# A streaming encoder step on one core: expert outputs turned from token rows to model columns, the residual added on VectorE, and two loads moved from GpSimd's queue to ScalarE's

## The chip, the cores and the metric

The kernel runs on one core of a Trainium2 chip. The metric is the device time of one execution in microseconds (us). The kernel before takes 2293.31 us in the median of three runs (2292.85, 2293.31 and 2297.24). The execution that the profiler recorded took 2292.85 us; its span, from the first to the last recorded instruction, is 2291.0 us.

In this text PE is TensorE (its weight loads are PEld), DVE is VectorE, ACT is ScalarE, POOL is GpSimd and SP is SyncE. ACT, SP and POOL can each issue DMAs; the 16 DMA engines are shared.

## The reference

One layer handles 256 prompt tokens (TP = 256) and 64 sample tokens, model width D = 2048. After attention, state space mixing and an output projection the layer ends with PEER, an expert layer over 16384 single-neuron experts. It is this part that matters here:

```python
def peer_ffn(x, w_peer_q, peer_keys, peer_u, peer_v):
    q = (xt @ w_peer_q).reshape(T, PEER_HEADS, 2, PEER_HALF)
    s = jnp.einsum('thcd,hcnd->thcn', q, peer_keys)
    ...                                   # top 16 of 128 x 128 keys for each of 8 heads, softmax gate g
    def expert_block(args):
        xb, eb, gb = args
        u = jnp.take(peer_u, eb, axis=0)
        act = jax.nn.gelu(jnp.einsum('td,thkd->thk', xb, u))
        v = jnp.take(peer_v, eb, axis=0)
        return jnp.einsum('thk,thkd->td', gb * act, v)

x = x + mix @ w_out
x = x + peer_ffn(rms_norm(x, norm2_g), w_peer_q, peer_keys, peer_u, peer_v)
```

## The kernel before

**Prompt tokens.** For the 256 prompt tokens nothing is gathered: the kernel runs all 16384 experts densely. They form 128 blocks of 128 experts, in three sections of 48, 48 and 32 blocks (`SECS`). Each section has two stretches. In the *hidden* stretch each block computes hidden = u . x for 128 experts and all 256 tokens: 16 chunks of the model width, each three matmuls (`product`, L1492 to L1494), with a 128x128 piece of the weights as the stationary operand and 256 token columns moving. ACT puts the result through gelu (L766) into `H`. In the *output* stretch each block multiplies its gated hidden values (128 experts x 256 tokens) by its 128x2048 piece of peer_v and accumulates over the section's blocks in all 8 PSUM banks (`outputs`, L1865 to L1867). Before the change the stationary operand there is a 128x128 piece of hidden values (`h_parts`) and 512 columns of weights move, so a PSUM bank holds 128 tokens x 512 model columns. At the end of a section DVE adds the banks into `acc` in SBUF (`evacuate`; L1442 is the copy of section 0).

**Split values.** All products are made of a high and a low part: high x high, high x low, low x high, hence three matmuls each. For every block of 1 MB of weights SP loads it into one of four slots of `ring` (`turn`, L399), ACT makes the high part of each quarter (`high_piece`, L502), and the low part is made by POOL (L473) up to the first section's hidden stretch, and by DVE (`low`, L863) from the first output stretch on. A quarter of `w_parts` is refilled when PE has used it. So in the output stretch a block is four quarters on PE, four 128x512 pieces on ACT and four on DVE, and ACT and DVE can be one block ahead of PE at most. For each block of the output stretch ACT also makes the high part of the hidden values (`hidden_high`, L774) and DVE gates them (`weighted`) and makes their low part (`hidden_low`); PE waits for that one (`h_lo`) before a block.

**Residual.** The layer's input to PEER, x, lies in DRAM as `x_tmp` with model columns on partitions. POOL loads it into `acc` (L480, 2 MB), and PE adds it into the PSUM banks in section 0 after the fourth output block: `residual_rows`, 64 matmuls against the identity (L1878).

**Sample tokens.** For the 64 sample tokens the chosen experts' rows are gathered: 64 indirect DMAs of peer_u rows and 64 of peer_v rows, 1 MB each, issued by POOL (L490) into three buffers, and multiplied on DVE (`gathered`, L1426 and L1431). The first of them is used at output block 6 of section 0 (`gather_at`). They need the ids, which ACT copies with four small DMAs at hidden block 46 (`sid`, L834 and L835), and the normalized sample rows `xs`, which POOL loads from `xs_tmp` (L483, two DMAs of 512 KB, semaphore `xs_in`).

**Order around the change.** Every engine runs a list written out by hand. At the end of section 0's hidden stretch (blocks 46 and 47) ACT issues the four id DMAs, then makes the first `h_parts` (L774), the four quarters of output block 0 (L502), and the last gelu. POOL ends its last low parts, waits for the ids, issues the load of `acc`, the two loads of `xs`, and then the gathers. Blocks of the output stretch of section 0 are called output blocks 0 to 47 here.

## Time and profile before

| | before |
|---|---|
| median of three runs | 2293.31 us |
| profiled execution | 2292.85 us, span 2291.0 us |
| PE busy | 2211.3 us, 97% |
| DVE busy | 1679.4 us, 73% |
| ACT busy | 1092.2 us, 48% |
| POOL busy | 577.9 us, 25% |
| DMA | 537.58 MB, mean 235 GB/s |

Three stretches of the profile matter. Up to about 700 us the projections, attention and the state space part run. Section 0's hidden stretch ends at 1116.7 us. The output stretches run from 1117.5 to 1386, from 1663.4 to 1924.6 and from 2109.9 to 2286.8 us, the hidden stretches of sections 1 and 2 between them. A matmul's duration in the profile is longer than the distance to the next one, because matmuls are pipelined; the rate is read from start to start. "Idle before" in a row is the time in which an engine had nothing to do before the instruction, and the arrow names what released it.

### The profile page before, as it was taken

The page shows a single profiled execution, that of the slowest core. Times are in us where ns is not written, and L with a number is a line of the kernel's source. Part 1 is how long each engine was busy: PE and PEld are TensorE (multiplying, and loading weights), DVE is VectorE, ACT ScalarE, POOL GpSimd, SP SyncE. Part 2 cuts the span into 40 slices and gives each one's busy share as a digit, 9 for nine tenths or more (in the row PEclk, how much of TensorE's full clock was granted, in tenths as well). Part 3 has the DMA queues.
Part 4 walks back from the last instruction along what each step waited for, and adds up shares of the span by engine and source line. Part 5 has one row for each costly group of instructions (what it writes and reads, how often), then busy time and mean ns, then how long its engine had stood idle before and what let it go on. Part 6 is the DMA issues. An engine that isn't in the chain of part 4 may idle for free.

```text
span 2291.0 us, 37337 instructions
## 1 busy us (share of the span) xinstructions
PE 2211.3 (97%) x14125; PEld 1995.1 (87%) x14125; DVE 1679.4 (73%) x2869; ACT 1092.2 (48%) x1999; POOL 577.9 (25%) x440
## 2 busy tenths in 40 slices
PE   7899999899999989999999999999999999999998
PEld 7785788778899989999988889999988888999887
DVE  8957873565374791889388898777679998778866
ACT  4234335554344545554545554444455554445554
POOL 4001320000066899457511111111101111111100
PEclk9999999999999999999999999999999999999999
DMA  6542226323343444676788898888779988888964
GB/s 230 124 116 76 83 76 198 132 74 111 149 160 133 163 157 170 204 240 219 250 352 352 353 362 312 312 329 309 297 261 357 362 351 338 311 328 309 348 216 163
DMA packets 126535, 537.58 MB, mean 235 GB/s; under 512 B 27648, under 2 KB 61872, under 8 KB 65680
## 3 DMA queue, kind: packets, MB, share of 16 engines
q1 hardware_dynamic: 61888, 358.62, 44.1%
q0 software_dynamic: 19888, 139.85, 14.8%
q10 hardware_dynamic: 44640, 37.56, 5.3%
q8 instruction: 71, 1.16, 0.2%
q14 instruction: 48, 0.39, 0.1%
HBM read 507.02 MB, written 28.38 MB: 234 GB/s over the span
## 4 chain that ended last, share of the span: by engine, by line
PE 61%; issue 19%; POOL 12%; DVE 6%; ACT 1%; DMA 0%; POOLq 0%; ACTq 0%; DVEq 0%
POOL w_parts L473 12%; PE psum L1865 10%; PE psum L1867 10%; PE psum L1866 10%; PE psum L1492 7%; PE psum L1493 7%; PE psum L1494 7%; DVE experts L863 3%; PE psum L1516 2%; DVE w_parts L863 1%; PE psum L1518 1%; PE psum L1517 1%; PE psum L1601 1%; PE psum L1600 1%; PE psum L1602 1%
## 5 line engine op out<-in xcount | busy, mean ns | idle before, releaser
L502 ACT ACTIVATE w_parts<-ring 128x512 fp32r<-128x512 f32 x1296 | 817.5, 632 | 1019.4 <-PE psum L1494 504.7
L863 DVE TENSOR_TENSOR w_parts<-ring,w_parts 128x512 fp32r<-128x512 f32 x1040 | 711.6, 696 | 425.2 <-ACT w_parts L502 420.7
L1492 PE MATMUL psum<-x_parts,w_parts 128*128 128x256 f32 (+1 forms) x2624 | 774.7, 295 | 30.2 <-POOL w_parts L473 13.6
L1493 PE MATMUL psum<-x_parts,w_parts 128*128 128x256 f32 (+1 forms) x2624 | 760.2, 290 | 0.0
L1494 PE MATMUL psum<-x_parts,w_parts 128*128 128x256 f32 (+1 forms) x2624 | 760.2, 290 | 0.0
L1492 PEld LDWEIGHTS psum<-x_parts,w_parts 128*128 128x128 f32 x2624 | 503.5, 192 | 40.4 <-issue 17.5
L1493 PEld LDWEIGHTS psum<-x_parts,w_parts 128*128 128x128 f32 x2624 | 504.1, 192 | 0.7
L1494 PEld LDWEIGHTS psum<-x_parts,w_parts 128*128 128x128 f32 x2624 | 503.7, 192 | 0.0
L473 POOL TENSOR_TENSOR w_parts<-ring,w_parts 128x512 fp32r<-128x512 f32 x256 | 358.9, 1416 | 207.1 <-ACT w_parts L502 201.7
L1865 PE MATMUL psum<-w_parts,h_parts 128*128 128x512 f32 x1024 | 398.7, 389 | 3.2 <-DVE h_parts L863 2.5
L1866 PE MATMUL psum<-w_parts,h_parts 128*128 128x512 f32 x1024 | 398.4, 389 | 0.0
L1867 PE MATMUL psum<-w_parts,h_parts 128*128 128x512 f32 x1024 | 398.4, 389 | 0.0
L1865 PEld LDWEIGHTS psum<-w_parts,h_parts 128*128 128x128 f32 x1024 | 192.2, 188 | 43.3 <-DVE w_parts L863 2.9
L1867 PEld LDWEIGHTS psum<-w_parts,h_parts 128*128 128x128 f32 x1024 | 192.2, 188 | 40.1
L1866 PEld LDWEIGHTS psum<-w_parts,h_parts 128*128 128x128 f32 x1024 | 192.2, 188 | 39.8
L863 DVE TENSOR_TENSOR experts<-experts 128x256 f32<-128x256 f32 (+10 forms) x329 | 196.2, 607 | 8.2 <-ACT experts L631 2.9
L490 POOL DMA_INDIRECT experts<-in_peer_v,experts x64 | 74.1, 1158 | 462.1 <-DVE experts L1431 377.7
L490 POOL DMA_INDIRECT experts<-in_peer_u_rows,experts x64 | 73.4, 1147 | 426.9 <-DVE experts L1426 426.0
L1431 DVE SCALAR_TENSOR_TENSOR experts<-experts 128x2048 f32<-128x2048 f32 x63 | 147.8, 2346 | 0.0
L1426 DVE SCALAR_TENSOR_TENSOR experts<-experts 128x2048 f32<-128x2048 f32 x64 | 146.3, 2286 | 0.0
L863 DVE TENSOR_TENSOR experts<-psum,experts 128x1024 f32<-128x1024 f32 (+4 forms) x130 | 107.3, 866 | 13.6 <-PE psum L1494 12.4
L1516 PE MATMUL psum<-w_parts,x_parts 128*128 128x512 f32 x192 | 84.8, 442 | 9.8 <-DVE w_parts L863 9.1
(223 smaller groups left out, 1993.7 us busy)
## 6 DMA issues: line engine op xcount, KB each, us to landing
ring<-in_peer_u SPq DMA_DIRECT2D x128, 1024.0 KB, 4.9
ring<-in_peer_v SPq DMA_DIRECT2D x128, 1024.0 KB, 5.0
ring<-in_w_in SPq DMA_DIRECT2D x32, 1024.0 KB, 5.4
ring<-in_w_out SPq DMA_DIRECT2D x16, 1024.0 KB, 4.8
ring<-in_w_pq SPq DMA_DIRECT2D x16, 1024.0 KB, 4.8
g_tmp<-experts ACTq DMA_DIRECT2D x16, 1024.0 KB, 5.9
experts<-g_tmp ACTq DMA_DIRECT2D x16, 1024.0 KB, 8.2
experts<-in_xT SPq DMA_DIRECT2D x8, 640.0 KB, 9.0
```

The lines of the kernel that those rows point to most:

```text
L473: pool.tensor_tensor(w_parts[:, q, 1, :], ring[:, k, 512 * q:512 * (q + 1)], w_parts[:, q, 0, :].bitcast(F32), ALU.subtract).then_inc(S["w ...
L490: pool.indirect_dma_start(rows[b], None, table, bass.IndirectOffsetOnAxis(ap=ids[:, k:k + 1], axis=0)).then_inc(S[f"gr{b}"], 16)
L502: act.activation(w_parts[:, q, 0, :], ring[:, b % SLOTS, 512 * q:512 * (q + 1)], ACT.Copy).then_inc(S["w_hi"], 1)
L863: return dve.tensor_tensor(out, a, b, op)
L1426: dve.scalar_tensor_tensor(row, row, 1.0, xs, ALU.mult, ALU.mult, accum_out=dots[:, k:k + 1]).then_inc(S["row_used"], 1)
L1431: dve.scalar_tensor_tensor(accs, row, coef[:, k:k + 1], accs, ALU.mult, ALU.add).then_inc(S["row_used"], 1)
L1492: pe.matmul(out, w_parts[:, q, 0, c], moving(0), start=start, stop=False)
L1493: pe.matmul(out, w_parts[:, q, 0, c], moving(1), start=False, stop=False)
L1494: return pe.matmul(out, w_parts[:, q, 1, c], moving(0), start=False, stop=stop)
L1865: pe.matmul(out, high, w_parts[:, q, 0, :], start=first, stop=False)
L1866: pe.matmul(out, high, w_parts[:, q, 1, :], start=False, stop=False)
L1867: ins = pe.matmul(out, low, w_parts[:, q, 0, :], start=False, stop=last)
```

## The change

The diff has four parts.

1. *Output matmuls.* In `outputs` the operands change places. Stationary is now a 128x128 piece of the weights (`w_parts`), moving are the 256 token columns of `h_parts`; it is the `product` of the hidden stretch. A PSUM bank holds two groups of 128 model columns x 256 tokens. Each quarter has 4 products of 3 matmuls with 256 columns where it had 2 x 3 with 512.
2. *Residual.* `residual_rows` goes. `evacuate` adds the bank to `acc` in section 0 too, where it copied.
3. *Loads.* The loads of `acc` and `xs` leave POOL. ACT issues them, with the wait for the ids (`sid`), just before the first `hidden_high` of section 0.
4. *Wait of DVE.* DVE waited for `xs_in` at the first gathered row; it now waits for it at the end of output block 1. A wait for `acc_in` stands in `evacuate`.

The last lines turn the output on the host side to the new layout; the DMAs that write it are the same.

```diff
--- before.py
+++ after.py
@@ -476,11 +476,6 @@
             low_parts(B_PQ, B_DVE)
 
             pool.wait_ge(S["sid"], 64)
-            pool.wait_ge(S["x_sv"], 16)
-            pool.dma_start(acc, io["x_tmp"][:, :, 0:TP]).then_inc(S["acc_in"], 16)
-            pool.wait_ge(S["xs_sv"], 16)
-            for half in range(2):
-                pool.dma_start(xs[64 * half:64 * half + 64, :], io["xs_tmp"]).then_inc(S["xs_in"], 16)
             pool.wait_ge(S["gs_mm"], TP // 4)
             for g in range(2 * PICKED):
                 b, k = g % 3, g % PICKED
@@ -799,6 +794,12 @@
                     act.wait_ge(S["h_lo"], SEC_AT[s])
                 for b in range(n):
                     if b == n - 1:
+                        if s == 0:
+                            act.wait_ge(S["sid"], 64)
+                            act.wait_ge(S["xs_sv"], 16)
+                            act.dma_start(acc, io["x_tmp"][:, :, 0:TP]).then_inc(S["acc_in"], 16)
+                            for half in range(2):
+                                act.dma_start(xs[64 * half:64 * half + 64, :], io["xs_tmp"]).then_inc(S["xs_in"], 16)
                         hidden_high(s, 0)
                     gates = gate_batches(b) if s == 0 else []
                     for q in range(4):
@@ -1420,8 +1421,6 @@
 
                 row, k = rows[g % 3], g % PICKED
                 dve.wait_ge(S[f"gr{g % 3}"], 16 * (g // 3 + 1))
-                if g == 0:
-                    dve.wait_ge(S["xs_in"], 32)
                 if g < PICKED:
                     dve.scalar_tensor_tensor(row, row, 1.0, xs, ALU.mult, ALU.mult, accum_out=dots[:, k:k + 1]).then_inc(S["row_used"], 1)
                 elif k == 0:
@@ -1438,10 +1437,9 @@
                 else:
                     dve.wait_ge(S["e_o"], 4 * s + p // 2 + 1)
                 a = acc[:, 2 * p:2 * p + 2, :].rearrange("p a b -> p (a b)")
-                if s == 0:
-                    dve.tensor_copy(a, bank(b)).then_inc(S["e_acc"], 1)
-                else:
-                    tt(a, bank(b), a, ALU.add).then_inc(S["e_acc"], 1)
+                if s == p == 0:
+                    dve.wait_ge(S["acc_in"], 16)
+                tt(a, bank(b), a, ALU.add).then_inc(S["e_acc"], 1)
 
             weighted(0, 0)
             for s in range(SECTIONS):
@@ -1470,6 +1468,8 @@
                     for g in gather_at(s, "v", k):
                         gathered(g)
                     low(j, 3)
+                    if s == 0 and k == 1:
+                        dve.wait_ge(S["xs_in"], 32)
                     if s == 1 and k == 4:
                         dve.wait_ge(S["gelu_s"], 1)
                         chain(tt(coef, coef, gs_, ALU.mult))
@@ -1854,29 +1854,21 @@
 
             def outputs(s, i, k, first=False, last=False):
 
+                n = SECS[s]
                 pe.wait_ge(S["h_lo"], i * 4 + (SEC_AT[s] + k + 1))
                 for q in range(4):
                     pe.wait_ge(S["v_lo"], i * 16 + (4 * (b_block(s) + k - B_DVE) + q + 1))
-                    for n in range(2):
-                        if first and q == 3:
-                            pe.wait_ge(S["h_g"], SEC_AT[s] + SECS[s] - 1 + n)
-                        out = bank((2 * q + n + 2) % 8)
-                        high, low = (h_parts[:, k % 2, p, 128 * n:128 * n + 128] for p in range(2))
-                        pe.matmul(out, high, w_parts[:, q, 0, :], start=first, stop=False)
-                        pe.matmul(out, high, w_parts[:, q, 1, :], start=False, stop=False)
-                        ins = pe.matmul(out, low, w_parts[:, q, 0, :], start=False, stop=last)
-                        if last and n == 0:
+                    for d in range(4):
+                        dd = 4 * q + d
+                        if first and dd == 12:
+                            pe.wait_ge(S["h_g"], SEC_AT[s] + n - 1)
+                        if first and dd == 14:
+                            pe.wait_ge(S["h_g"], SEC_AT[s] + n)
+                        out = psum[:, (dd // 2 + 2) % 8, TP * (dd % 2):TP * (dd % 2 + 1)]
+                        ins = product(out, q, 128 * d, lambda p: h_parts[:, k % 2, p, :], first and dd % 2 == 0, last and dd % 2 == 1)
+                        if last and d == 1:
                             ins.then_inc(S["e_o"], 1)
                     ins.then_inc(S["w_used"], 1)
-
-            def residual_rows():
-
-                pe.wait_ge(S["acc_in"], 16)
-                for q in range(4):
-                    for n in range(2):
-                        for d in range(4):
-                            pe.matmul(psum[:, (2 * q + n + 2) % 8, 128 * d:128 * d + 128], acc[:, 4 * q + d, 128 * n:128 * n + 128],
-                                      ident[:, :], start=False, stop=False)
 
             for s in range(SECTIONS):
                 n = SECS[s]
@@ -1909,8 +1901,6 @@
                     pe.wait_ge(S["e_acc"], 8 * s)
                 for k in range(SLOTS):
                     outputs(s, 0, k, first=k == 0)
-                if s == 0:
-                    residual_rows()
                 with pe.Fori(1, n // SLOTS - 1) as i:
                     for k in range(SLOTS):
                         outputs(s, i, k)
@@ -1987,5 +1977,5 @@
     st = st.reshape(2, SSM_N, 2, 2, GP).transpose(2, 3, 4, 0, 1).reshape(2, 2, 1, 1, GROUPS, SSM_N)
     kp, ks = (k[s].reshape(1, 1, -1, HEADS, 2, HD) for s in (slice(0, T_PROMPT), slice(T_PROMPT, T)))
     vp, vs = (v[s].reshape(1, 1, -1, HEADS, 2 * HD) for s in (slice(0, T_PROMPT), slice(T_PROMPT, T)))
-    y = np.ascontiguousarray(yT.reshape(P, 4, 2, COLS).transpose(2, 0, 1, 3).reshape(T_PROMPT, D))
+    y = np.ascontiguousarray(yT.transpose(2, 1, 0).reshape(T_PROMPT, D))
     return (y[None], ys[None], kp, vp, st[0, 0], st[0, 1], ks, vs, st[1, 0], st[1, 1])
```

**PE, from the last product of the hidden stretch to the first products of output block 0.** `x_parts` are the tokens, `w_parts` the weights, `h_parts` the hidden values. Before:

```order
L1492 MATMUL psum<-x_parts,w_parts 128x256
L1493 MATMUL psum<-x_parts,w_parts 128x256
L1494 MATMUL psum<-x_parts,w_parts 128x256
L1865 MATMUL psum<-w_parts,h_parts 128x512
L1866 MATMUL psum<-w_parts,h_parts 128x512
L1867 MATMUL psum<-w_parts,h_parts 128x512
```

Now:

```order
L1492 MATMUL psum<-x_parts,w_parts 128x256
L1493 MATMUL psum<-x_parts,w_parts 128x256
L1494 MATMUL psum<-x_parts,w_parts 128x256
L1492 MATMUL psum<-h_parts,w_parts 128x256
L1493 MATMUL psum<-h_parts,w_parts 128x256
L1494 MATMUL psum<-h_parts,w_parts 128x256
```

An output block is 8 such trios before and 16 now, the same shape as in the hidden stretch.

**ACT, from the gelu of hidden block 46 to the quarters of output block 0.** Before:

```order
L766 ACTIVATE experts<-psum 128x256 [waits w_used]
L834 DMA experts<-experts 64x64 [waits picks,eid]
L835 DMA experts<-experts 64x64
L834 DMA experts<-experts 64x64
L835 DMA experts<-experts 64x64
L774 ACTIVATE h_parts<-experts 128x256 [waits e_w]
L502 ACTIVATE w_parts<-ring 128x512 [waits w_used,slot0]
L502 ACTIVATE w_parts<-ring 128x512 [waits w_used] x3
```

Now (the code stands five lines higher; L800 and L802 are new):

```order
L761 ACTIVATE experts<-psum 128x256 [waits w_used]
L835 DMA experts<-experts 64x64 [waits picks,eid]
L836 DMA experts<-experts 64x64
L835 DMA experts<-experts 64x64
L836 DMA experts<-experts 64x64
L800 DMA experts<-x_tmp 128x16x256 [waits xs_sv,sid]
L802 DMA experts<-xs_tmp 64x2048 x2
L769 ACTIVATE h_parts<-experts 128x256 [waits e_w]
L497 ACTIVATE w_parts<-ring 128x512 [waits w_used,slot0]
L497 ACTIVATE w_parts<-ring 128x512 [waits w_used] x3
```

The wait for the ids' landing and three DMA issues now stand between the ids' issue and the first `h_parts`.

**DVE, output blocks 1 and 2 of section 0.** `experts` 128x256 is the gating of the hidden values, `w_parts` a quarter's low part, `h_parts` the hidden values' low part. Before:

```order
L863 TENSOR_TENSOR experts<-experts 128x256 [waits h_g]
L863 TENSOR_TENSOR w_parts<-ring,w_parts 128x512 [waits w_hi]
L863 TENSOR_TENSOR h_parts<-experts,h_parts 128x256 [waits h_hi]
L863 TENSOR_TENSOR w_parts<-ring,w_parts 128x512 [waits w_hi] x3
L863 TENSOR_TENSOR experts<-experts 128x256 [waits h_g]
L863 TENSOR_TENSOR w_parts<-ring,w_parts 128x512 [waits w_hi]
L863 TENSOR_TENSOR h_parts<-experts,h_parts 128x256 [waits h_hi]
```

Now:

```order
L864 TENSOR_TENSOR experts<-experts 128x256 [waits h_g]
L864 TENSOR_TENSOR w_parts<-ring,w_parts 128x512 [waits w_hi]
L864 TENSOR_TENSOR h_parts<-experts,h_parts 128x256 [waits h_hi]
L864 TENSOR_TENSOR w_parts<-ring,w_parts 128x512 [waits w_hi] x2
L864 TENSOR_TENSOR w_parts<-ring,w_parts 128x512 [waits w_hi,xs_in]
L864 TENSOR_TENSOR experts<-experts 128x256 [waits h_g]
L864 TENSOR_TENSOR w_parts<-ring,w_parts 128x512 [waits w_hi]
L864 TENSOR_TENSOR h_parts<-experts,h_parts 128x256 [waits h_hi]
```

The first quarter of output block 2 now waits for `xs_in`, and with it all that follows on DVE.

## Rows read from the trace of the kernel before

**Rows 1.** The page's busy times and its chain of work that ended last.

```profile
PE 2211.3 (97%) x14125; PEld 1995.1 (87%) x14125; DVE 1679.4 (73%) x2869; ACT 1092.2 (48%) x1999; POOL 577.9 (25%) x440
PE 61%; issue 19%; POOL 12%; DVE 6%; ACT 1%; DMA 0%; POOLq 0%; ACTq 0%; DVEq 0%
```

**Rows 2.** Stretches: length, PE, PEld, DVE, ACT, POOL busy, PE clock, DMA share, GB/s.

```profile
1386.00:1663.20 277.20, 276.42 (x2304) 276.36 (x2304) 205.14 (x270) 134.51 (x240) 38.12 (x33) 1.00 0.82 313
1663.40:1924.80 261.40, 261.32 (x1154) 216.05 (x1152) 225.38 (x319) 136.46 (x242) 35.96 (x31) 1.00 0.86 335
```

**Rows 3.** Who waited for whom in section 1's output stretch, ACT.

```profile
ACT w_parts L502 <- PE psum L1867: 124.7, 192, 0.8
```

**Rows 4.** PE by time: start, duration, line; section 1's first and last matmuls.

```profile
1386.87 0.36 PE L1492 MATMUL psum<-x_parts,w_parts 128*128 128x256 f32 x1 [0.78 <-DVE experts L1442]
...
1663.30 0.28 PE L1494 MATMUL psum<-x_parts,w_parts 128*128 128x256 f32 x1
1663.41 0.40 PE L1865 MATMUL psum<-w_parts,h_parts 128*128 128x512 f32 x1
...
1924.34 0.39 PE L1867 MATMUL psum<-w_parts,h_parts 128*128 128x512 f32 x1
```

**Rows 5.** PE by time: the residual matmuls and the output block behind them.

```profile
1139.38 0.38 PE L1878 MATMUL psum<-ident,experts 128*128 128x128 f32 x2
...
1146.44 0.48 PE L1865 MATMUL psum<-w_parts,h_parts 128*128 128x512 f32 x1
```

**Rows 6.** ACT by time: id DMAs, first hidden high part (ACTq issues DMAs).

```profile
1113.80 0.62 ACTq L835 DMA_DIRECT2D experts<-experts  x1
1114.47 0.42 ACT L774 ACTIVATE h_parts<-experts 128x256 fp32r<-128x256 f32 x1 [2.46 <-issue]
```

**Rows 7.** POOL by time: it waits for the ids, then loads and gathers.

```profile
1118.53 1.18 POOL L480 DMA_DIRECT2D experts<-x_tmp  x1 [5.42 <-DMA experts<-experts]
1119.70 1.08 POOL L483 DMA_DIRECT2D experts<-xs_tmp  x2
1121.09 1.02 POOL L490 DMA_INDIRECT experts<-in_peer_u_rows,experts  x1 [0.30 <-issue]
```

**Rows 8.** DVE and PE by time around output block 0.

```profile
1115.44 0.69 DVE L863 TENSOR_TENSOR w_parts<-ring,w_parts 128x512 fp32r<-128x512 f32 x1 [16.79 <-ACT w_parts L502]
...
1117.50 0.47 PE L1865 MATMUL psum<-w_parts,h_parts 128*128 128x512 f32 x1 [0.68 <-issue]
...
1123.93 0.69 DVE L863 TENSOR_TENSOR w_parts<-ring,w_parts 128x512 fp32r<-128x512 f32 x1 [0.67 <-ACT w_parts L502]
```

**Rows 9.** Landing times (after the issue) of L480, the load of acc, then of L483, xs.

```profile
DMA to landing us min/median/max: 13.0/13.0/13.0
DMA to landing us min/median/max: 16.3/18.3/20.3
```

**Rows 10.** DMA from 1120 to 1152 us: all, then by queue (q0 POOL, q1 SP).

```profile
DMA packets 1711, 10.75 MB, mean 336 GB/s; under 512 B 144, under 2 KB 144, under 8 KB 656
q0 software_dynamic: 1038, 5.75, 52.7%
q1 hardware_dynamic: 672, 4.98, 47.5%
```

**Rows 11.** PE by time: matmuls after an idle time of 4.93 us.

```profile
633.92 0.60 PE L1492 MATMUL psum<-x_parts,w_parts 128*128 128x320 f32 x1 [4.93 <-issue]
...
634.86 0.47 PE L1492 MATMUL psum<-x_parts,w_parts 128*128 128x320 f32 x1
...
638.06 0.42 PE L1492 MATMUL psum<-x_parts,w_parts 128*128 128x320 f32 x1
...
639.05 0.31 PE L1492 MATMUL psum<-x_parts,w_parts 128*128 128x320 f32 x1
```

**Rows 12.** DVE instructions from 1380 us on: add from PSUM, and the copy.

```profile
L863 DVE TENSOR_TENSOR experts<-psum,experts 128x512 f32<-128x512 f32 x16 | 10.3, 683 | 0.0
L1442 DVE COPY experts<-psum x8: 683/684/686, 1386.0 to 1424.3; 128x512 f32<-128x512 f32 x8
```

## The prediction

> **What bounds the kernel now.** I read the page first. PE is busy for 97% of the span and no other engine for more than 73%; in the chain that ended last PE has 61% and "issue" 19%, time in which nothing was waited for [rows 1]. An average over stages does not say what an output block costs, so I asked for the busy times of section 1's two stretches. PE is busy for all but 0.8 us of 277.20 in the hidden stretch and for all but 0.1 us of 261.40 in the output stretch, at the full clock of 2.4 GHz [rows 2]. The waits agree: in the output stretch ACT waits 192 times for a PE matmul, 124.7 us in all [rows 3]. PE sets the pace, and what changes on PE there is paid in full.
>
> The rate is read from starts. The hidden stretch: from 1386.87 to 1663.30 us lie 2303 steps of 256 columns, 120.0 ns each. The output stretch: from 1663.41 to 1924.34 lie 1151 steps of 512 columns, 226.7 ns each [rows 4]. At 2.4 GHz the columns alone take 106.7 and 213.3 ns. So each matmul pays 13.4 ns on top, whatever its width.
>
> **Output matmuls.** The new form is in shape exactly the hidden one: stationary a 128x128 piece of w_parts, 256 columns moving. A block goes from 24 x 226.7 = 5.441 us to 48 x 120.0 = 5.762 us, +0.321 us; over 128 blocks +41.0 us. It is 3072 more matmuls at 13.4 ns. ACT and DVE hide none of it, since they wait for PE; they get slack.
>
> A rule speaks against this term. The Trainium skill (TensorE: Matmul & The Clock Gate, section "Back-to-back issue gap") gives a lone matmul's gap as N/2.4 plus about 2.5 ns. By it a block would go from 5.18 to 5.24 us, and the term would be an estimated 8 us. This case's rows say 13.4 ns at both widths, so they decide [rows 4].
>
> **Residual.** The 64 matmuls go: PE starts them at 1139.38 and the next block at 1146.44 us, so -7.06 us [rows 5]. The add on DVE costs no more than the copy that it replaces, 683 against 684 ns [rows 12]: 0.
>
> **The loads on ACT (step A).** Before, ACT issues the last id DMA at 1113.80 us and goes on at once with the first h_parts at 1114.47 [rows 6]. POOL is the one that waits for the ids, 5.42 us, until 1118.53 [rows 7]. POOL has nothing left to do for PE then, so its wait is free. ACT's is not: behind the wait in its queue stand the high part of hidden block 0, four quarters of weights and the last gelu; DVE waits for these, and PE for DVE. ACT will be held until about 1118.5 and then issues three DMAs. Its own id issue takes 0.62 us [rows 6], so about 1.9 us; nothing at the least, and POOL's 1.18 + 1.08 us for the same three at the most [rows 7]. The first h_parts then starts at 1120.4 instead of 1114.47, 5.9 us later (4.0 to 6.3). In the trace before, PE's output block 0 starts right behind that chain, after only 0.68 us of idle time [rows 8]; there is no cover. PE starts at 1123.4.
>
> PE is then idle for over 6 us, and its clock falls. After 4.93 us of idle time the trace shows 12 steps of 320 columns from 634.86 to 638.06 us, 267 ns each, which is 1.2 GHz (320 / 1.2), where 147 ns would be the full clock (320 / 2.4 + 13.4); at 639.05 it is full again [rows 11]. From 633.92 on that is some 15 steps, 15 x 0.12 = 1.8 us lost for each such gap.
>
> **DVE's wait for xs (step B).** This wait moves from output block 6 to the end of output block 1, while its transfer starts later. DVE finishes the last quarter of output block 1 at 1124.6 before, 7.1 us after PE's start [rows 8]; now at about 1123.4 + 7.5 + 1.8, near 1132. Behind the wait stand the low parts of output block 2 and its hidden_low. From the first of these to PE's first matmul it takes 1117.50 - 1115.44 = 2.06 us [rows 8]. PE has work until 1123.4 + 2 x 5.76 + 1.8 = 1136.7, so xs must have landed by 1134.6.
>
> When does it land? Before, acc was issued at 1118.53 and landed after 13.0 us, xs was issued behind it and landed 16.3 and 20.3 us after its issue, so at about 1136 and 1140 us [rows 7, 9]. The gathers were queued behind xs on POOL's queue. Now acc and xs go out on ACT's queue at 1118.5 to 1120.4, and POOL sends the first three gathers at 1118.5, into a competing queue. Both are 3 MB (3.15 million bytes each). SP adds two ring loads before the stall stops it (2.10 million), for a ring slot is freed only by a low part. The DMA engines are full at this time: 10.75 MB in 32 us, 336 GB/s [rows 10]. If all 8.4 MB share, xs ends at 1120 + 25 = 1145 us. The bounds: if acc and xs had the rate to themselves 3.15 MB would take 9.4 us, 1130; if they got a third of it, 28 us, 1148.5, and with some loss 1152. I take 1145, as the moved load is the last of its queue and the gathers are ahead of it.
>
> **The sum.** Before, output block 2 starts at 1117.50 + 2 x 5.44 = 1128.4. Now it starts at 1145 + 2.06 = 1147.1: +18.7 us, which contains step A and its cold time. Then +1.8 for the clock after this second gap, 126 x 0.321 = +40.4 for the other blocks, and -7.06. Together +53.8 on the profiled span of 2291.0 us. The execution lies 1.85 us above its span, and the median of the runs another 0.46: 2347.1 us. Everything else is at 0: POOL's free 2.3 us of issue and the later layout change nothing that PE waits for.
>
> **Rivals.**
> 1. *Step B is covered.* The load is fast enough on ACT's queue (xs in by 1134.6). Then 5.9 + 1.8 + 2 x 0.32 + 40.4 - 7.06 = +41.7 us, 2335. For it: that queue would need 3.15 MB in 14 us, 225 GB/s of 336. Against: POOL's queue had 52.7% beside SP's 47.5% [rows 10], and now there are three.
> 2. *Three queues, a third each.* 3.15 MB at 112 GB/s from 1120.4 end at 1148.5: +57.3, 2350.6. Against: gathers that end earlier give their share back. The Trainium skill (DMA: Bandwidth & Descriptors, section "Queues, rings and completion order") says that each DMA engine goes round its queues packet by packet. Rows 10 agree for two queues. No row shows three.
> 3. *Neither wait reaches PE*, only the rate counts: 41.0 - 7.06 = +34, 2327. Against: the 0.68 us of idle time in rows 8.
> 4. *Ring loads starve too.* Three queues delay SP's loads beyond ACT's need, another 10 us: 2360. A ring load has some three blocks, 17 us, before it is needed.
> 5. *The other side: faster.* The fixed 13.4 ns could belong to the operands of the old output form and of the hidden one for separate reasons, and be gone with h_parts moving. At 2.5 ns a block takes 48 x 109.2 = 5.24 us, 126 x -0.20 = -25.1, and 18.7 + 1.8 - 25.1 - 7.06 = -11.7: 2281.6. The whole change is no slower from a step of 111.1 ns down (126 x 48 x 8.9 ns = 53.8). Against: 2303 steps of the same shape at 120.0 ns [rows 4].
>
> **How the numbers follow.** A change of this kernel under 0.2% can't be told from none. Forecast 0.50 (2341 to 2354 with xs in between 1139 and 1152), rival 1 0.20, rival 2 0.16, rival 3 0.05, rival 4 0.06, rival 5 0.02, no change for a reason that I don't see 0.01. All but the last two are slower: 0.97. The range leaves out rivals 3, 4 and 5: 2331 to 2357.
>
> **What would show it.** Output blocks of 5.76 us with 120 ns steps prove the main term; 5.44 or less refutes it. Step A: PE idle for 6 to 7 us before its first h_parts matmul, put down to DVE or ACT, and a low part on DVE 5.9 us later. Step B: DVE idle between output blocks 1 and 2 until xs lands, a second PE gap of about 10 us ahead of output block 2, and matmuls of double length behind each gap. A single gap means rival 1; the landing time of the two xs loads decides between forecast and rival 2. No L1878 rows. The forecast is wrong if the two stretches of rows 2 differ in some other way, or if the DMA engines take the new queue before the gathers.

## The result, and the profile after

The changed kernel takes 2347.14 us in the median of four runs (2345.45 to 2352.65), against 2294.71 us for the kernel before in the same comparison. The ratio is 1.0234, with a 95% interval from 1.0221 to 1.0247: 2.3% slower. The profiled execution took 2347.72 us and has a span of 2345.9 us, 54.9 us more than the span of before.

The page of the changed kernel: busy times, and the chain that ended last.

```profile
PE 2253.5 (96%) x17133; PEld 2158.4 (92%) x17133; DVE 1678.6 (72%) x2869; ACT 1091.8 (47%) x1999; POOL 575.2 (25%) x437
PE 61%; issue 19%; POOL 12%; DVE 5%; DMA 1%; ACT 1%; ACTq 0%; POOLq 0%; DVEq 0%
```

PE has 3008 more instructions (3072 more output matmuls, 64 fewer for the residual) and 42.2 us more busy time; DVE, ACT and POOL keep their busy times to within 3 us [rows 1]. The rest of the 54.9 us must be time in which PE stands. "DMA 1%" is new in the chain: a transfer has come onto the path.

PE by time in the changed kernel (start, duration, line; in brackets the idle time before and what ended it). The rows are the last and first matmuls of the stretches, as in rows 4 and 8.

```profile
1120.81 0.28 PE L1494 MATMUL psum<-x_parts,w_parts 128*128 128x256 f32 x1
1129.76 0.55 PE L1492 MATMUL psum<-h_parts,w_parts 128*128 128x256 f32 x1 [8.67 <-DVE h_parts L864]
1130.11 0.42 PE L1493 MATMUL psum<-h_parts,w_parts 128*128 128x256 f32 x1
1143.95 0.28 PE L1494 MATMUL psum<-h_parts,w_parts 128*128 128x256 f32 x1
1149.55 0.58 PE L1492 MATMUL psum<-h_parts,w_parts 128*128 128x256 f32 x1 [5.31 <-DVE h_parts L864]
1416.98 0.36 PE L1492 MATMUL psum<-x_parts,w_parts 128*128 128x256 f32 x1 [0.70 <-DVE experts L864]
1693.53 0.28 PE L1492 MATMUL psum<-h_parts,w_parts 128*128 128x256 f32 x1
1969.88 0.28 PE L1494 MATMUL psum<-h_parts,w_parts 128*128 128x256 f32 x1
1970.87 0.36 PE L1492 MATMUL psum<-x_parts,w_parts 128*128 128x256 f32 x1 [0.70 <-DVE experts L864]
2155.26 0.28 PE L1492 MATMUL psum<-h_parts,w_parts 128*128 128x256 f32 x1
2341.86 0.28 PE L1494 MATMUL psum<-h_parts,w_parts 128*128 128x256 f32 x1
```

There are two gaps, one ahead of output block 0 and one ahead of output block 2, both ended by the low part of h_parts on DVE. In section 1's output stretch 2303 steps lie between 1693.53 and 1969.88 us, 120.0 ns each, as in the hidden stretch. Set against the same places of before the difference of 54.9 us falls apart like this:

| from, to | before | after | difference | forecast |
|---|---|---|---|---|
| start of the span, last hidden matmul of section 0 | 1116.54 | 1120.81 | +4.3 | 0 |
| that, first matmul of output block 0 | 1117.50 | 1129.76 | +8.0 | +5.9 |
| that, first matmul of output block 2 | 1128.4 (worked out) | 1149.55 | +8.9 | +12.8 |
| that, first hidden matmul of section 1 | 1386.87 | 1416.98 | +9.0 | +9.5 |
| section 1 hidden | 1663.41 | 1693.53 | 0.0 | 0 |
| section 1 output | 1925.51 | 1970.87 | +15.2 | +15.4 |
| section 2 hidden | 2109.89 | 2155.26 | 0.0 | 0 |
| section 2 output, last matmul | 2286.55 | 2341.86 | +9.9 | +10.3 |

The rows of the table add up to 55.3 us: what follows the last matmul is 0.4 us shorter than before. Four matmuls of before that the table uses are not among rows 1 to 12; they read:

```profile
1116.54 0.28 PE L1494 MATMUL psum<-x_parts,w_parts 128*128 128x256 f32 x1
1925.51 0.36 PE L1492 MATMUL psum<-x_parts,w_parts 128*128 128x256 f32 x1 [0.78 <-DVE experts L863]
2109.89 0.40 PE L1865 MATMUL psum<-w_parts,h_parts 128*128 128x512 f32 x1
2286.55 0.39 PE L1867 MATMUL psum<-w_parts,h_parts 128*128 128x512 f32 x1
```

The first line of the table is not the change's: nothing there was touched, and the same place lies at 1117.2 to 1121.1 us in the profiled executions of the experiments below. Without it the change costs 50.6 us of span.

ACT by time in the changed kernel, from the id DMAs to the first high part. ACTq rows are its DMA issues.

```profile
1117.57 0.62 ACTq L836 DMA_DIRECT2D experts<-experts  x1
1122.64 0.60 ACTq L800 DMA_DIRECT2D experts<-x_tmp  x1
1123.26 3.42 ACTq L802 DMA_DIRECT2D experts<-xs_tmp  x2
1126.73 0.42 ACT L769 ACTIVATE h_parts<-experts 128x256 fp32r<-128x256 f32 x1 [10.45 <-issue]
```

ACT waits from 1118.19 to 1122.64 us for the ids, and then stands 4.09 us on three issues, of which the two of xs take 3.42. Before, the first high part followed the ids' issue at once [rows 6].

DVE at its new wait, and the landing of the two xs loads after their issue:

```profile
1139.18 0.69 DVE L864 TENSOR_TENSOR w_parts<-ring,w_parts 128x512 fp32r<-128x512 f32 x1 [0.75 <-ACT w_parts L497]
1147.53 0.69 DVE L864 TENSOR_TENSOR w_parts<-ring,w_parts 128x512 fp32r<-128x512 f32 x1 [7.66 <-DMA experts<-xs_tmp]
DMA to landing us min/median/max: 21.4/21.6/21.7
```

DVE stands 7.66 us until xs has landed, and PE starts 2.02 us after DVE goes on. The two loads do not have the same issue time: the first of them holds ACT for 2.77 us and the second for 0.62, so the second is issued at 1126.1 us and is the one that DVE waits for.

The clock behind the two gaps, in windows of 4 us (length; busy time of PE, PEld, DVE, ACT, POOL; granted clock as a share of 2.4 GHz; DMA share, GB/s):

```profile
1128.00:1132.00 4.00, 2.24 (x10) 2.27 (x11) 2.87 (x6) 1.80 (x5) 0.00 (x0) 0.50 1.02 405
1148.00:1152.00 4.00, 2.46 (x11) 2.46 (x12) 2.69 (x6) 0.42 (x1) 0.00 (x0) 0.50 0.25 66
```

Both gaps are followed by matmuls at 1.2 GHz. Output blocks 0 and 1 last 1144.07 - 1129.76 = 14.3 us instead of 11.5.

### The profile page after: what moved, and what is told of

It is laid out like the page before. It is cut to its first block, busy times and chain, and to the rows that moved or that the text cites. A ratio compares the mean times of both kernels' runs of the same rounds, so it can differ in the third digit from the quotient of the medians.

```text
span 2345.9 us, 43355 instructions
## 1 busy us (share of the span) xinstructions
PE 2253.5 (96%) x17133; PEld 2158.4 (92%) x17133; DVE 1678.6 (72%) x2869; ACT 1091.8 (47%) x1999; POOL 575.2 (25%) x437
## 3 DMA queue, kind: packets, MB, share of 16 engines
q1 hardware_dynamic: 61888, 358.62, 43.7%
## 4 chain that ended last, share of the span: by engine, by line
PE 61%; issue 19%; POOL 12%; DVE 5%; DMA 1%; ACT 1%; ACTq 0%; POOLq 0%; DVEq 0%
PE psum L1492 17%; PE psum L1494 17%; PE psum L1493 17%; POOL w_parts L473 12%; DVE experts L864 3%; PE psum L1516 2%; DVE w_parts L864 1%; PE psum L1518 1%; PE psum L1517 1%; DMA experts<-xs_tmp 1%; PE psum L1601 1%; PE psum L1600 1%; PE psum L1521 1%; PE psum L1602 1%; PE psum L1522 1%
## 5 line engine op out<-in xcount | busy, mean ns | idle before, releaser
L1492 PE MATMUL psum<-h_parts,w_parts 128*128 128x256 f32 x2048 | 582.0, 284 | 16.1 <-DVE h_parts L864 16.1
L1493 PE MATMUL psum<-h_parts,w_parts 128*128 128x256 f32 x2048 | 581.5, 284 | 0.0
L1494 PE MATMUL psum<-h_parts,w_parts 128*128 128x256 f32 x2048 | 581.4, 284 | 0.0
L1492 PEld LDWEIGHTS psum<-h_parts,w_parts 128*128 128x128 f32 x2048 | 395.3, 193 | 16.7 <-issue 8.8
L1493 PEld LDWEIGHTS psum<-h_parts,w_parts 128*128 128x128 f32 x2048 | 395.3, 193 | 0.0
L1494 PEld LDWEIGHTS psum<-h_parts,w_parts 128*128 128x128 f32 x2048 | 395.2, 193 | 0.0
L485 POOL DMA_INDIRECT experts<-in_peer_u_rows,experts x64 | 73.3, 1145 | 460.6 <-DVE experts L1425 454.4
L864 DVE TENSOR_TENSOR experts<-psum,experts 128x1024 f32<-128x1024 f32 (+4 forms) x138 | 112.9, 854 | 13.6 <-PE psum L1494 12.4
```

Of the source, the lines that this page charges most:

```text
L485: pool.indirect_dma_start(rows[b], None, table, bass.IndirectOffsetOnAxis(ap=ids[:, k:k + 1], axis=0)).then_inc(S[f"gr{b}"], 16)
L864: return dve.tensor_tensor(out, a, b, op)
L1492: pe.matmul(out, w_parts[:, q, 0, c], moving(0), start=start, stop=False)
L1493: pe.matmul(out, w_parts[:, q, 0, c], moving(1), start=False, stop=False)
L1494: return pe.matmul(out, w_parts[:, q, 1, c], moving(0), start=False, stop=stop)
```

## The experiments

All ratios are to the kernel before, in the same comparison. A ratio of 1.001 is 2.3 us. Medians of the changed kernel (2347.14 us) come from the first comparison and those of the experiments from later ones; where the text sets one against the other, the table behind experiment 10 gives the same difference from the profiled executions, in which only the changed part is counted.

**1. The matmuls alone.** The loads go back to POOL and DVE's wait to the first gathered row.

```diff
+            pool.wait_ge(S["x_sv"], 16)
+            pool.dma_start(acc, io["x_tmp"][:, :, 0:TP]).then_inc(S["acc_in"], 16)
+            ...                                   # and the two loads of xs
-                        if s == 0:                # on ACT: the wait for sid and the three loads
-                            ...
+                if g == 0:
+                    dve.wait_ge(S["xs_in"], 32)
-                    if s == 0 and k == 1:
-                        dve.wait_ge(S["xs_in"], 32)
```

> Parts 1 and 2 of the change alone: the new output matmuls and the residual added by VectorE; the two loads stay on GpSimd's queue and VectorE waits for xs at the first gathered row. My theory: TensorE pays 13.4 ns for each of 3072 more matmuls and saves the 64 residual matmuls: +41.0 - 7.06 = +34 us over the kernel before, ratio 1.0148, no gap on TensorE ahead of output blocks 0 or 2. Rival 'the loads are the cause': under +10 us. Rival 'the fixed part is that of the operands': near 0.

Measured: 2327.07 us, ratio 1.0141 (1.0124 to 1.0158). The profiled span is 2324.8 us, 33.8 more than before, of which 1.4 lie ahead of the change: 32.4 without them. No gap stands ahead of output block 0:

```profile
1117.96 0.28 PE L1493 MATMUL psum<-x_parts,w_parts 128*128 128x256 f32 x1
1118.48 0.36 PE L1491 MATMUL psum<-h_parts,w_parts 128*128 128x256 f32 x1 [0.25 <-issue]
```

The new matmuls, less the residual ones, make three fifths of the loss. The forecast of 34 us lies within the interval (28.5 to 36.3 us); both rivals fall.

**2. The loads alone.** The kernel before with parts 3 and 4 of the change; it keeps its output and residual matmuls.

```diff
+                        if s == 0:
+                            act.wait_ge(S["sid"], 64)
+                            act.wait_ge(S["xs_sv"], 16)
+                            act.dma_start(acc, io["x_tmp"][:, :, 0:TP]).then_inc(S["acc_in"], 16)
+                            for half in range(2):
+                                act.dma_start(xs[64 * half:64 * half + 64, :], io["xs_tmp"]).then_inc(S["xs_in"], 16)
                         hidden_high(s, 0)
+                    if s == 0 and k == 1:
+                        dve.wait_ge(S["xs_in"], 32)
```

> Parts 3 and 4 alone: the loads of acc and xs issued by ScalarE behind its wait for the ids, and VectorE's wait for xs after output block 1; the output matmuls and residual matmuls are those of before. Theory: ScalarE is held 8.0 us (step A as measured in the changed kernel), and output block 2 starts when xs has landed, 16.9 us later than before; with 1 to 2 us of slow clock behind the gap +18 us, ratio 1.0078. Two gaps, the second longer than the changed kernel's 5.5 us, since blocks of 5.44 us are over sooner and the landing stays. Rival 'additive gaps' (the gaps cost 8.0 + 5.5 whatever the blocks): +15 us. Rival 'the load is delayed by slower matmuls': under +5 us.

Measured: 2317.10 us, ratio 1.0095 (1.0078 to 1.0112). PE by time:

```profile
1126.16 0.77 PE L1866 MATMUL psum<-w_parts,h_parts 128*128 128x512 f32 x1 [8.61 <-DVE h_parts L864]
1146.64 0.80 PE L1866 MATMUL psum<-w_parts,h_parts 128*128 128x512 f32 x1 [7.24 <-DVE h_parts L864]
```

The first gap is the same 8.6 us, the second grew from 5.3 to 7.2, as it must where the blocks are over sooner and the landing stays. The rivals fall, the one with equal gaps by its time as well: the ratio makes 21.8 us (17.9 to 25.7), not 15. Clock losses are larger here than I allowed: what follows the second gap in section 0 is 2.1 us longer than before, and section 2's output stretch 1.5 us. There PE waits 2.47 us for DVE in both kernels; in this execution the matmuls behind that wait start 0.43 us apart for 3 us, at 1.2 GHz, and in the execution of before none does. The windows behind the wait, here and in the execution of before (read as the windows above):

```profile
2274.00:2278.00 4.00, 3.69 (x10) 2.96 (x11) 1.39 (x4) 0.63 (x1) 0.00 (x0) 0.57 0.34 88
2254.00:2258.00 4.00, 4.00 (x18) 3.29 (x19) 2.37 (x5) 1.26 (x2) 0.00 (x0) 1.00 0.41 131
```

So a single profiled execution can differ from another by 1.5 us for this alone.

**3. DVE's wait back at the first gathered row,** the loads still on ACT.

```diff
-                    if s == 0 and k == 1:
-                        dve.wait_ge(S["xs_in"], 32)
+                if g == 0:
+                    dve.wait_ge(S["xs_in"], 32)
```

> The changed kernel with VectorE's wait for xs put back to the first gathered row (output block 6); the loads stay on ScalarE. Theory: step B goes whole, since xs lands some 13 us before its first use: the gap of 5.5 us and 1.3 us of slow clock, so 6.8 us less than the changed kernel, about +45.6 us over before, ratio 1.0199; step A's gap of 8.7 us stays. Rival 'the landing is what counts': the time stays at +52 us because the wait only moves to block 6.

Measured: 2340.21 us, ratio 1.0192 (1.0175 to 1.0209). Only the first gap is left (8.86 us, at 1129.92). In medians 6.9 us less than the changed kernel, and 7.0 in the profiled executions from the last hidden matmul of section 0 on: step B cost that much on top of step A.

**4. The loads back on POOL,** DVE's wait still at output block 1. The first two parts of experiment 1's diff, without its last.

> The changed kernel with the two loads back on GpSimd's queue ahead of the gathers, VectorE's wait for xs still after output block 1. Theory: no gap ahead of output block 0; xs lands at about 1140 us as before (its queue does not share with the gathers), so output block 2 starts at 1142.6 instead of 1128.4, a gap of some 13.5 us; 14.2 + 1.5 + 40.4 - 7.06 = +49 us, ratio 1.0214: nearly as slow as the changed kernel, the two steps overlap. Rival 'third queue' (xs is late only because three queues compete): it lands by 1130 and the time is +34 us.

Measured: 2343.30 us, ratio 1.0205 (1.0188 to 1.0222). PE and DVE by time:

```profile
1120.28 0.36 PE L1491 MATMUL psum<-h_parts,w_parts 128*128 128x256 f32 x1
1144.59 0.58 PE L1491 MATMUL psum<-h_parts,w_parts 128*128 128x256 f32 x1 [12.56 <-DVE h_parts L863]
1142.57 0.69 DVE L863 TENSOR_TENSOR w_parts<-ring,w_parts 128x512 fp32r<-128x512 f32 x1 [14.90 <-DMA experts<-xs_tmp]
```

The early wait alone, with the loads where they were, makes one gap of 12.56 us. Removing step A gives back only 3.8 us of medians (2347.14 to 2343.30; 2.4 in the profiled executions), though its gap was 8.7: what PE does not lose ahead of block 0 it loses ahead of block 2, because both end at the landing of xs. xs landed 16.2 and 19.2 us after its issue here and 21.4 to 21.7 us in the changed kernel. So moving the loads to a third queue, beside the gathers and not ahead of them, costs a few us, but it is not why xs is late.

**5. Is it the number of matmuls or the operand?** The kernel before, each output matmul cut in two.

```diff
-                        pe.matmul(out, high, w_parts[:, q, 0, :], start=first, stop=False)
-                        pe.matmul(out, high, w_parts[:, q, 1, :], start=False, stop=False)
-                        ins = pe.matmul(out, low, w_parts[:, q, 0, :], start=False, stop=last)
+                        for c in range(2):
+                            cs = slice(256 * c, 256 * c + 256)
+                            pe.matmul(out[:, cs], high, w_parts[:, q, 0, cs], start=first and c == 0, stop=False)
+                            pe.matmul(out[:, cs], high, w_parts[:, q, 1, cs], start=False, stop=False)
+                            ins = pe.matmul(out[:, cs], low, w_parts[:, q, 0, cs], start=False, stop=last and c == 1)
```

> The kernel before with each output matmul cut in two: h_parts stays the stationary operand, 256 columns of weights move instead of 512, so an output block is 48 matmuls instead of 24; nothing else is changed. Theory: the fixed 13.4 ns belongs to each matmul, whichever operand is stationary: steps of 120 ns and 3072 x 13.4 ns = +41 us, ratio 1.018. Rival 'it is the operand': the new form is slow because weights are loaded as stationary operands and refilled while in use; then this one stays within +10 us.

Measured: 2337.69 us, ratio 1.0171 (1.0156 to 1.0187), 39 us. PE by time:

```profile
1689.79 0.28 PE L1868 MATMUL psum<-w_parts,h_parts 128*128 128x256 f32 x1
1689.91 0.28 PE L1869 MATMUL psum<-w_parts,h_parts 128*128 128x256 f32 x1
1691.47 0.28 PE L1867 MATMUL psum<-w_parts,h_parts 128*128 128x256 f32 x1
```

14 steps in 1.68 us, 120 ns, with h_parts stationary. Each matmul pays its 13.4 ns whichever operand is loaded. Every matmul of these kernels has its own weight load (17133 of each on the page of the changed kernel), and cutting a matmul in two doubles both; whether the 13.4 ns belongs to the matmul or to the load is not shown.

**6. ACT issues the loads later,** behind the high parts of output block 1, with DVE's wait at the first gathered row.

```diff
                         high(b0 + k + 1)
+                    if s == 0 and k == 0:
+                        act.wait_ge(S["sid"], 64)
+                        ...                       # acc, then the two of xs
```

> The changed kernel with the loads still on ScalarE, but behind the high parts of output block 1, when the ids have landed; VectorE's wait for xs at the first gathered row. Theory: the queue does no harm, only the place: both gaps go, and the time is that of the new matmuls alone, +30 us as they measured (ratio 1.0141). Rival 'ScalarE's issue time': issuing takes 4 us, and TensorE waits for the next high parts; +34 us or more. Rival 'third queue': ring loads come late, a gap of some us within output blocks 3 to 6.

Measured: 2339.44 us, ratio 1.0178 (1.0162 to 1.0193). My theory fell. PE has no gap ahead of block 0 but one of 7.92 us ahead of block 2, and ACT shows why:

```profile
1126.69 0.60 ACTq L843 DMA_DIRECT2D experts<-x_tmp  x1
1127.32 9.86 ACTq L845 DMA_DIRECT2D experts<-xs_tmp  x2
1137.28 0.42 ACT L769 ACTIVATE h_parts<-experts 128x256 fp32r<-128x256 f32 x1 [10.01 <-issue]
```

ACT stands 9.86 us on issuing xs, 9.14 of them on the first of the two. The rival with the issue time was right, and its 4 us were too low.

**7. The changed kernel with xs ahead of acc.**

```diff
-                            act.dma_start(acc, io["x_tmp"][:, :, 0:TP]).then_inc(S["acc_in"], 16)
                             for half in range(2):
                                 act.dma_start(xs[64 * half:64 * half + 64, :], io["xs_tmp"]).then_inc(S["xs_in"], 16)
+                            act.dma_start(acc, io["x_tmp"][:, :, 0:TP]).then_inc(S["acc_in"], 16)
```

> The changed kernel with the two loads of xs issued ahead of the load of acc. Theory: xs was late because 2 MB of acc stood ahead of it in its queue; now it lands some 10 us after its issue, by 1135, before VectorE gets to its wait, and step B goes: 6.9 us less than the changed kernel, about that of the kernel with the wait moved back (ratio 1.0192). Rival 'the gathers are ahead': xs shares with them and still lands at 1140 or later; under 3 us less. Step A's gap stays in both.

Measured: 2337.10 us, ratio 1.0173 (1.0158 to 1.0189), 10 us less than the changed kernel in medians. ACT's issues, the landing of the xs loads, and PE's only gap:

```profile
1121.15 1.12 ACTq L801 DMA_DIRECT2D experts<-xs_tmp  x2
1122.30 0.63 ACTq L802 DMA_DIRECT2D experts<-x_tmp  x1
DMA to landing us min/median/max: 4.8/6.7/8.5
1126.01 0.55 PE L1492 MATMUL psum<-h_parts,w_parts 128*128 128x256 f32 x1 [6.18 <-DVE h_parts L864]
```

xs lands after at most 8.5 us, and step B is gone. From the first issue to the first high part it takes 1.82 us instead of 4.09, so step A shrank too, from 8.67 to 6.18. The rival, xs at 1140 us or later, falls. But this run does not separate acc from the gathers, since xs is now issued ahead of both:

```profile
1121.39 1.03 POOL L485 DMA_INDIRECT experts<-in_peer_u_rows,experts  x1 [5.28 <-DMA experts<-experts]
```

**8. Both: ACT issues later, and xs ahead of acc.** The diff is that of experiment 6 with the order of experiment 7.

> As the kernel with the loads on ScalarE behind the high parts of output block 1, but the two loads of xs are issued ahead of the load of acc. There ScalarE stood 9.9 us on issuing xs behind the 2048 pieces of 1 KB of acc, with the gathers in flight, and TensorE 7.9 us. Theory: an issue takes long only behind acc in the same queue; with acc last the three issues take under 2 us, TensorE has no gap, and the time is that of the new matmuls alone (ratio 1.0141). Rival: the third queue or the gathers hold ScalarE whatever the order; a gap of some us stays and the ratio is near 1.017.

Measured: 2327.62 us, ratio 1.0137 (1.0121 to 1.0152), the time of the matmuls alone (1.0141). The profiled span is 2324.7 us, against 2324.8. The issues of xs take 1.12 us. So ScalarE's queue is harmless where nothing late is waited for and the load of acc is the last in it. Here the three gathers are issued ahead of xs, the last of them at 1122.63 us, and acc behind it. ACT's issue of xs, and its landing:

```profile
1124.43 1.12 ACTq L844 DMA_DIRECT2D experts<-xs_tmp  x2
DMA to landing us min/median/max: 9.8/13.0/16.2
```

xs takes 9.8 and 16.2 us here, where it took 4.8 and 8.5 ahead of the gathers (experiment 7); so acc is not all that delays it. SP's ring loads run beside it here and stand still in experiment 7, and which of the two adds how much was not tried. Against experiment 6, which differs in the order alone, xs lands some 3 us sooner after its issue (12.5 and 19.2 us there), and ACT is free 8.7 us sooner.

**9. The same 13.4 ns, used the other way.** In the hidden stretches of sections 1 and 2 the two matmuls with the high weights become one of 512 columns.

```diff
-                        ins = product(bank(b % 2, TP), q, 128 * d, lambda p: x_parts[:, p, dc, 0:TP], dc == 0, dc == DC - 1)
+                            both = psum[:, b % 2, :].rearrange("p (a t) -> p a t", a=2)
+                            pe.matmul(both, w_parts[:, q, 0, c], x_parts[:, :, dc, 0:TP], start=dc == 0, stop=False)
+                            ins = pe.matmul(bank(b % 2, TP), w_parts[:, q, 1, c], x_parts[:, 0, dc, 0:TP], start=False, stop=dc == DC - 1)
                     ...                       # on ACT, in place of the gelu from PSUM:
+                act.activation(H[:, k, :], psum[:, k % 2, TP:2 * TP], ACT.Copy).then_inc(S["h_x"], 1)
                     ...                       # on DVE; ACT's gelu follows it:
+                tt(H[:, k, :], H[:, k, :], bank(k % 2, TP), ALU.add).then_inc(S["h_c"], 1)
```

> The kernel before with the same rule used the other way, in the hidden stretches of sections 1 and 2: the two matmuls with the high part of the weights become one with 512 moving columns (high and low part of the tokens side by side) into the two halves of the bank; ScalarE copies one half to SBUF and VectorE adds the other before the gelu. A block is 16 x (226.7 + 120.0) = 5.547 us instead of 5.762: 80 x -0.214 = -17 us, ratio 0.9925. Rival 'the new chain shows': ScalarE's copy and VectorE's add make TensorE wait at block ends, and the gain is under 5 us or a loss.

Measured: 2305.56 us, ratio 1.0035 (1.0021 to 1.0049). Slower: the rival. The waits in section 1's hidden stretch (us in total, times, longest):

```profile
DVE experts L878 <- ACT experts L774: 40.1, 46, 1.0
PEld psum L1878 <- DVE w_parts L878: 12.7, 33, 1.2
```

DVE waits 46 times for ACT's copy ahead of its add, and PE waits 33 times for a low part that stands behind the add.

**10. The add behind that low part.**

```diff
-                    if b:
-                        combined(s, b - 1)
                     ...
                     low(a_block(s) + b, 3)
+                    if b:
+                        combined(s, b - 1)
```

> As the kernel with 512 moving columns in the hidden stretches of sections 1 and 2, but VectorE adds the second half behind the last low part of the next block, not ahead of it. There a block's steps took 5.55 us as worked out, and TensorE lost some 0.38 us more in two of three blocks waiting for a quarter's low part, 14.5 us in section 1, which is more than the 10.3 us gained. Theory: the add stood ahead of that low part; the loss goes and -17 us remain, ratio 0.9925. Rival: VectorE has too little time in blocks with a gathered row wherever the add stands (4 x 0.69 + 0.42 + 2.35 = 5.5 us against 5.55): it stays within +-5 us of before.

Measured: 2288.09 us, ratio 0.9955 (0.9942 to 0.9969): faster than both kernels, 10 us less than before in medians and not 17. The profiled execution gains less: from the last hidden matmul of section 0 on it is 6.4 us shorter than that of before. Its own waits in the profile from section 1 on:

```profile
DVE experts L878 <- ACT experts L774: 2.0, 2, 1.0
PEld psum L1878 <- DVE w_parts L878: 2.4, 2, 1.2
```

and section 1's hidden stretch:

```profile
1388.00:1659.40 271.40, 271.37 (x1536) 235.48 (x1537) 217.12 (x315) 147.95 (x285) 38.05 (x33) 1.00 0.84 318
```

The waits are all but gone and PE is busy throughout, 271.4 us where it was 276.5, so 5.1 us gained of the 10.3 worked out, and 3.4 of 6.8 in section 2. 768 pairs of a wide and a narrow matmul take 353 ns each, not 346.7. The 512 columns of the wide one are two separate pieces of 256 here; whether that costs the 7 ns was not tried apart. Section 2's output stretch takes 2.6 us back: two waits for low parts near its start, and 1.2 GHz behind the same wait of 2.47 us as in experiment 2.

**All kernels from one mark on.** The profiled executions, from the start of the last hidden matmul of section 0 to the end of the span. What lies ahead of it is the same code in all of them.

| experiment | from the mark on, us | more than before | ratio of all runs |
|---|---|---|---|
| before | 1174.5 | | |
| changed | 1225.1 | +50.6 | 1.0234 |
| 1, matmuls alone | 1206.8 | +32.4 | 1.0141 |
| 2, loads alone | 1195.5 | +21.1 | 1.0095 |
| 3, DVE's wait back | 1218.1 | +43.7 | 1.0192 |
| 4, loads back on POOL | 1222.7 | +48.3 | 1.0205 |
| 5, old form in halves | 1215.3 | +40.9 | 1.0171 |
| 6, ACT issues later | 1218.8 | +44.3 | 1.0178 |
| 7, xs ahead of acc | 1215.2 | +40.7 | 1.0173 |
| 8, both | 1206.8 | +32.3 | 1.0137 |
| 9, wide hidden matmuls | 1183.9 | +9.4 | 1.0035 |
| 10, with the add later | 1168.1 | -6.4 | 0.9955 |

## Why the prediction was right, and where it was not

The time was forecast at 2347.1 us and is 2347.14. It is nearer than its steps deserve, since some missed in opposite directions.

*Output matmuls, +41.0 us.* Right. Steps of 120.0 ns in the profile after. The sections' rows of the table give 15.2 and 9.9 us where 15.4 and 10.3 were worked out, experiment 1 gives the term less the residual (32.4 us from the mark on, where 34 was said), and experiment 5 shows its cause, the count of matmuls (each with its weight load): 40.9 us from the mark on. Rival 5 is out. So is the rule of the Trainium skill (TensorE: Matmul & The Clock Gate, section "Back-to-back issue gap") as a figure for these matmuls: the fixed part that it puts at about 2.5 ns for a lone matmul is 13.4 ns here, at 256 and 512 columns and with either operand stationary. The prediction says "whatever its width", and that is too much: the 64 residual matmuls of 128 columns, whose values are not split, take 7.06 us [rows 5], 110 ns each where the columns alone take 53.3.

*Residual, -7.06 us.* Right. In experiment 1 section 0's output stretch, from its first matmul to the next hidden one, goes from 269.37 to 277.41 us, +8.0; section 1's, with as many blocks and no residual, grows by 15.2. The residual is worth the difference, 7.2 us.

*Step A, ACT's wait for the ids and its issues.* The mechanism was right, the size was not: 8.0 us for a forecast of 5.9, above the 6.3 that I gave as the most. The wait for the ids came out as said: it ended at 1122.64 us, 1118.4 if the 4.3 us ahead of the change are taken off, where 1118.5 was said. The failed term is "its own id issue takes 0.62 us, so about 1.9 us": three issues took 4.09 us. I took the price of an issue from the last of four small DMAs, with no large one in front of it. The bound, POOL's 2.26 us, did have xs behind acc, but on POOL's queue that cost nothing: 0.55 us for each of the two. On ACT's queue the two of xs stood behind acc and took 3.42 us, 9.86 us in experiment 6, and 1.12 us as soon as acc was behind them (experiments 7 and 8).

*Step B, DVE's wait for xs.* The place and the mechanism were right; experiments 3 and 4 show them, the latter that the wait makes a gap of 12.56 us without step A. The forecast put output block 2 at 18.7 us later; it was 16.9 (8.0 + 8.9). xs landed at 1147.5 us, and 1143.3 if the 4.3 us ahead of the change are taken off, where 1145 was said. The reason that I gave was that the moved load is the last of its queue and that the gathers are ahead of it. That acc stood ahead counts: issued first, xs lands in at most 8.5 us and step B is gone (experiment 7). But then xs is ahead of the gathers as well, and behind them, with acc last, it takes up to 16.2 us (experiment 8); how the 21.7 us divide stays open. Part of what acc cost was not transfer: it held ACT, and with it the issue of the second load of xs, for 2.77 us where an issue takes 0.5 to 0.6, and no term of the forecast had that. So my calculation, all bytes at the mean rate, gave about the right time for a mixture that was not shared as I thought. Rival 1 is out, and rival 2 as well, as 1148.5 is some 5 us too late. So are rivals 3 and 4: both waits reach PE, and no third gap follows in section 0.

*The clock.* Both gaps were followed by 1.2 GHz. Blocks 0 and 1 lost 2.8 us to it where 1.8 was allowed; the loss is hidden in step B. Behind the second gap it was about 1.3 us (9.0 us between the two marks of the table, of which the blocks make 14.7 and the residual -7.06), for 1.8.

*What was left out.* The stretch ahead of the change was 4.3 us longer in this execution. Taken off, the profiled span grew by 50.6 us where 53.8 were forecast: it is 3.2 us that the forecast missed by, and that the median came out within 0.1 us is luck. The median of before was higher by 1.4 us in the comparison than in the three runs that I had, so the difference of medians is 52.4 us.

## What to carry to other kernels

On a stream of matmuls that sets the pace, count the matmuls and not only their columns: read the step at the widths in question, take the fixed part, and prefer the operand order with the wider moving side. A load or a wait that is free on an engine with nothing left to do is not free on the engine that feeds the pace; name what is queued behind it, and what it waits for. Where several loads share one queue, issue first the one that is waited for, and last the large one that is needed late: on ScalarE's queue acc held up both the transfer behind it and the engine that issued it. Whether its 2 MB or its pieces of 1 KB did that was not tried.

## What the runs showed that I had not expected

- Issuing a DMA can take long. On ACT's queue the two issues of xs took 1.12 us with nothing large ahead, but 3.42 and 9.86 us behind the 2 MB load of acc, which is read in pieces of 1 KB; the engine does nothing else meanwhile. On POOL's queue the same two took 1.08 us behind acc. Why it was 3.42 in one place and 9.86 in the other stays open.
- Two gaps that end at the same transfer do not add up. Over the matmuls alone step A without B costs 11.3 us (experiment 3), step B without A 15.9 us (experiment 4), and both together 18.3 us, from the mark on; in medians 13.1, 16.2 and 20.1.
- A pair of one matmul with 512 moving columns in two pieces and one with 256 takes 353 ns where 346.7 was worked out (experiment 10); the cause of the 7 ns stays open.
- The clock need not fall at the same place each time: behind the same wait of 2.47 us in section 2's output stretch it stayed at 2.4 GHz in the profiled execution of before and was at 1.2 GHz in those of experiments 2 and 10, for 1.5 us.
